# Dilated attention with row-split scores, and sums of squares from two float32r products

**Trace summary.** One profiled execution on the slowest core, in us unless ns is written; L12 is line 12 of the kernel. 1 busy time (PEld: TensorE's weight loads), 2 busy tenths in 40 slices (PEclk: granted clock), 3 DMA queues, 4 the chain that ended last, 5 costly groups with the idle time before them and its releaser, 6 DMA issues.

```text
span 2250.1 us, 39099 instructions
## 1 busy us (share of the span) xinstructions
PE 2195.8 (98%) x13971; PEld 1964.5 (87%) x13971; DVE 1650.3 (73%) x1920; ACT 1246.0 (55%) x1666; POOL 716.0 (32%) x547
## 2 busy tenths in 40 slices
PE   8999998999999999999999999999999999998998
PEld 6888998888888899899888888999888888887887
DVE  7876887887787667666887787644887688686873
ACT  5654654665665444454665466454665466445662
POOL 3431662442342211211343243200342244222432
PEclk9999999999999999999999999999999999999999
DMA  6665743665566544444466566544566566533662
GB/s 202 195 205 185 240 157 96 185 202 183 183 188 210 168 151 148 143 147 149 150 194 210 162 190 212 161 137 135 163 192 200 165 193 203 170 105 115 193 212 96
DMA packets 371155, 387.89 MB, mean 172 GB/s; under 512 B 11334, under 2 KB 366031, under 8 KB 371056
## 3 DMA queue, kind: packets, MB, share of 16 engines
q1 hardware_dynamic: 357104, 369.14, 52.7%
q10 hardware_dynamic: 13952, 17.41, 2.4%
HBM read 376.02 MB, written 10.49 MB: 172 GB/s over the span
## 4 chain that ended last, share of the span: by engine, by line
PE 84%; DVE 7%; issue 3%; ACT 2%; POOL 2%; ACTq 0%; DMA 0%; POOLq 0%; DVEq 0%
PE ps L789 42%; PE ps L790 22%; PE ps L743 3%; PE ps L745 3%; PE ps L744 3%; DVE wlo L1584 2%; DVE xg L1602 1%; PE ps L946 1%; PE ps L833 1%; PE ps L900 1%; PE ps L835 1%; PE ps L834 1%; PE ps L764 1%; PE ps L766 1%; PE ps L765 1%
## 5 line engine op out<-in xcount | busy, mean ns | idle before, releaser
L789 PE MATMUL ps<-xg,whi 128*128 128x512 f32 x2816 | 986.7, 395 | 10.2 <-DVE xg L1602 6.5
L1584 DVE TENSOR_TENSOR wlo<-raw,whi 128x1024 fp32r<-128x1024 f32 (+2 forms) x652 | 901.0, 1397 | 124.9 <-ACT whi L1213 124.8
L1213 ACT ACTIVATE whi<-raw 128x1024 fp32r<-128x1024 f32 (+2 forms) x652 | 720.9, 1114 | 229.8 <-PE ps L790 146.5
L790 PE MATMUL ps<-xg,wlo 128*128 128x256 f32 x2816 | 786.8, 279 | 0.0
L789 PEld LDWEIGHTS ps<-xg,whi 128*128 128x128 f32 x2816 | 528.5, 188 | 136.7 <-issue 8.3
L790 PEld LDWEIGHTS ps<-xg,wlo 128*128 128x128 f32 x2816 | 531.9, 189 | 0.2
L789 PE MATMUL ps<-hT,whi 128*128 128x512 f32 x1408 | 488.5, 392 | 0.0
L790 PE MATMUL ps<-hT,wlo 128*128 128x256 f32 x1408 | 393.5, 280 | 0.0
L789 PEld LDWEIGHTS ps<-hT,whi 128*128 128x128 f32 x1408 | 264.2, 188 | 58.4
L2113 POOL TENSOR_TENSOR gate_r<-gate,r 128x512 f32<-128x512 f32 x88 | 189.5, 2153 | 296.2 <-DVE gate L1662 296.2
L790 PEld LDWEIGHTS ps<-hT,wlo 128*128 128x128 f32 x1408 | 264.4, 188 | 0.0
(11 more groups left out here) (254 smaller groups left out, 3094.2 us busy)
## 6 DMA issues: line engine op xcount, KB each, us to landing
raw<-in_ffn_w_in SPq DMA_DIRECT2D x352, 512.0 KB, 3.5
raw<-in_ffn_w_out SPq DMA_DIRECT2D x64, 768.0 KB, 5.0
raw<-in_ffn_w_out SPq DMA_DIRECT2D x64, 640.0 KB, 5.0
raw<-in_w_kv SPq DMA_DIRECT2D x48, 512.0 KB, 4.3
raw<-in_a_w_in SPq DMA_DIRECT2D x32, 512.0 KB, 4.5
raw<-in_b_w_q SPq DMA_DIRECT2D x24, 512.0 KB, 3.9
raw<-in_sb_w_qkv SPq DMA_DIRECT2D x24, 512.0 KB, 4.2
bias_by_distance<-bias_rows ACTq DMA_DIRECT2D x12, 768.0 KB, 4.7
```

The source lines that it names most:

```text
L789: nc.tensor.matmul(out, whi[:, par, w], both, start=first and k == 0, stop=False)
L790: mm = nc.tensor.matmul(out[:, 0:T], wlo[:, par, w], both[:, 0:T], start=False, stop=last and k == total - 1)
L1213: nc.scalar.activation(whi[:, par, off:off + size], raw[:, 2 * par + half, :size], ACT.Copy).then_inc(hi_done, 1)
L1584: nc.vector.tensor_tensor(wlo[:, par, off:off + size], raw[:, 2 * par + half, :size], whi[:, par, off:off + size].bitcast(F32), ALU.subtra ...
```

**Starting point.**

| what | value |
|---|---|
| time, median of 3 executions | 2254.9 us (2251.91 to 2255.04) |
| the profiled execution's own time | 2251.88 us |
| its span in the trace | 2250.1 us, granted TensorE clock 0.993 |
| busy over the span | PE 98%, PEld 87%, DVE 73%, ACT 55%, POOL 32% |
| 760 to 1052 us (292 us) | PE 288.16, DVE 201.06, ACT 143.01, POOL 57.14 us busy; DMA share 0.49 |

**Reference program.**

```python
def _rms(x, gain):
    y = x * lax.rsqrt(jnp.mean(x * x, axis=-1, keepdims=True) + EPS)
    return y * gain

# _shared_kv: keys and values of the three groups
kv = (_rms(x, kv_norm) @ w_kv).reshape(bsz, seq, 2, B_GROUPS, B_HEADS, B_HEAD_DIM)
k, v = _rms(kv[:, :, 0], k_gain[:, None, :]), kv[:, :, 1]

# _dilated_attention
q = (h @ w_q).reshape(bsz, seq, B_GROUPS, B_HEADS, B_HEAD_DIM)
q = _rms(q, q_gain[:, None, :]) * (B_HEAD_DIM ** -0.5)
for g, (window, dil) in enumerate(((128, 1), (512, 4), (2048, 16))):   # per block of 128 queries
    s = einsum('birhd,bjrhd->bhrij', qb, kb) + bias[g]                 # masked outside the band
    lse = logsumexp(s)
    o_g = einsum('bhrij,bjrhd->birhd', exp(s - lse), vb)
o = sum over g of softmax_g(lse) * o_g
out = o @ w_o
```

**Patch.** Queries are kept once, without zero halves. The scores of a head contract over the 64 rows of its own head only. In group 1 the two heads of each pair change places (the weights' columns are reordered before the launch), so that for any head group 1 lies in the other row half than groups 0 and 2; the matmuls of groups 0 and 1 are issued in turn, each into its own bank. The squares move from GpSimd to ScalarE, twice: in float32 and rounded to float32r. VectorE subtracts the two, and TensorE sums both parts with float32r products. On ScalarE and VectorE the new steps stand between the two halves of the weight split.

```diff
-    dl_q = sb("dl_q", [P, GROUPS, 2, 2 * T], F32, region)
+    dl_q = sb("dl_q", [P, GROUPS, 2 * T], F32, region)
+    dl_sq_hi = sb("dl_sq_hi", [P, 2 * T], F32R, region)
+    dl_sq_lo = sb("dl_sq_lo", [P, 2 * T], F32R, region)
+    dl_blk = sb("dl_blk", [P, P], F32R, region)
+    def dl_scores(keys):
+        at0 = 0 if keys == T else T
+        return ps[:, DL_BANK:DL_BANK + GROUPS, at0:at0 + keys]
+    def dl_rows(a, g):
+        odd = (a + (g == SWAPPED)) % 2
+        return slice(HD * odd, HD * (odd + 1))
 # TensorE, sums of squares
-                    pe.wait_ge(dl_sqd, n + 1)
+                    pe.wait_ge(dl_sqlo, n + 1)
...
-                    nc.tensor.matmul(ps[:, BANK_SUM, :], const("blk64"), dl_sq[:, :], start=True, stop=True).then_inc(dl_ss, 1)
+                    nc.tensor.matmul(ps[:, BANK_SUM, :], dl_blk[:, :], dl_sq_hi[:, :], start=True, stop=False)
+                    nc.tensor.matmul(ps[:, BANK_SUM, :], dl_blk[:, :], dl_sq_lo[:, :], start=False, stop=True).then_inc(dl_ss, 1)
 # TensorE, scores
-                    for tile, keys in ((1, T), (0, P)):
-                        for g in range(GROUPS):
-                            mm = nc.tensor.matmul(dl_blocks(dl_ps, keys)[:, g, :], dl_q[:, g, a % 2, first + P * tile:first + P * (tile + 1)],
-                                                  dl_k[:, u % 2, g, first:first + keys], start=True, stop=True)
+                    for groups in ((0, SWAPPED), (2,)):
+                        for tile, keys in ((1, T), (0, P)):
+                            for g in groups:
+                                rows = dl_rows(a, g)
+                                mm = nc.tensor.matmul(dl_scores(keys)[:, g, :], dl_q[rows, g, first + P * tile:first + P * (tile + 1)],
+                                                      dl_k[rows, u % 2, g, first:first + keys], start=True, stop=True,
+                                                      tile_position=(rows.start, 0))
 # ScalarE
+            def squared(t):
+                n = dl_qk_number(t)
+                act.wait_ge(evac_done, st["fill"] + t + 3)
+                if n:
+                    act.wait_ge(dl_sqlo, n)
+                    act.wait_ge(dl_ss, n)
+                nc.scalar.activation(dl_sq[:, :], dl_t[:, t % 2, :], ACT.Square)
+                nc.scalar.activation(dl_sq_hi[:, :], dl_t[:, t % 2, :], ACT.Square).then_inc(dl_sqd, 1)
...
+                    split_high(n + 2, (n + 2) // 2, n % 2, kinds[n + 2], (0,))
...
-                    split_high(n + 2, (n + 2) // 2, n % 2, kinds[n + 2], (0, 1) if t else (1,))
+                    if not dl_slot(t)[2]:
+                        squared(t)
+                    split_high(n + 2, (n + 2) // 2, n % 2, kinds[n + 2], (1,))
 # VectorE, queries
-                        for odd in range(2):
-                            rows = slice(HD * odd, HD * (odd + 1))
-                            op = nc.vector.scalar_tensor_tensor(dl_q[rows, g, odd, :], dl_t[rows, slot % 2, :], q_gain[rows, g:g + 1],
-                                                                dl_rr[rows, :], ALU.mult, ALU.mult)
+                        op = nc.vector.scalar_tensor_tensor(dl_q[:, g, :], dl_t[:, slot % 2, :], q_gain[:, g:g + 1],
+                                                            dl_rr[:, :], ALU.mult, ALU.mult)
 # VectorE, slot loop
-                    split_low(n + 2, (n + 2) // 2, n % 2, kinds[n + 2], (0, 1) if t else (1,))
+                    split_low(n + 2, (n + 2) // 2, n % 2, kinds[n + 2], (0,) if t else ())
+                    if not values:
+                        s = dl_qk_number(t)
+                        dve.wait_ge(dl_sqd, s + 1)
+                        if s:
+                            dve.wait_ge(dl_ss, s)
+                        nc.vector.tensor_tensor(dl_sq_lo[:, :], dl_sq[:, :], dl_sq_hi[:, :].bitcast(F32), ALU.subtract).then_inc(dl_sqlo, 1)
+                    split_low(n + 2, (n + 2) // 2, n % 2, kinds[n + 2], (1,))
 # GpSimd
-            nc.gpsimd.memset(dl_q[:, :, :, :], 0.0).then_inc(dl_zero, 1)
...
-                    nc.gpsimd.tensor_tensor(dl_sq[:, :], dl_t[:, t % 2, :], dl_t[:, t % 2, :], ALU.mult).then_inc(dl_sqd, 1)
```

More of the change, by code:

```diff
@@ L46 @@
 QKV = GROUPS * HEADS * HD
+SWAPPED = 1
 A_HEADS = 8
@@ L495, in build_program @@
     q_gain_ready = sem("q_gain_ready")
-    dl_sqd, dl_ss, dl_ln, dl_rrd, dl_qkd = [sem(n) for n in ("dl_sqd", "dl_ss", "dl_ln", "dl_rrd", "dl_qkd")]
+    dl_sqd, dl_sqlo, dl_blkr, dl_ss, dl_ln, dl_rrd, dl_qkd = [sem(n) for n in ("dl_sqd", "dl_sqlo", "dl_blkr", "dl_ss", "dl_ln", "dl_rrd", "dl_qkd")]
     dl_bias_in0, dl_bias_in1 = [sem(n) for n in ("dl_bias_in0", "dl_bias_in1")]
@@ L499, in build_program @@
         sem(n) for n in ("dl_scored", "dl_biased", "dl_neg", "dl_exp", "dl_rd", "dl_sc0", "dl_sc1")]
-    dl_turned, dl_PTd, dl_pv, dl_ohi, dl_zero = [sem(n) for n in ("dl_turned", "dl_PTd", "dl_pv", "dl_ohi", "dl_zero")]
+    dl_turned, dl_PTd, dl_pv, dl_ohi = [sem(n) for n in ("dl_turned", "dl_PTd", "dl_pv", "dl_ohi")]
     DL_UNIT = 3 * GROUPS
@@ L942, in steps @@
                     n = dl_qk_number(slot)
-                    pe.wait_ge(dl_sqd, n + 1)
+                    pe.wait_ge(dl_sqlo, n + 1)
                     if n:
                         pe.wait_ge(dl_ln, n)
-                    nc.tensor.matmul(ps[:, BANK_SUM, :], const("blk64"), dl_sq[:, :], start=True, stop=True).then_inc(dl_ss, 1)
+                    else:
+                        pe.wait_ge(dl_blkr, 1)
+                    nc.tensor.matmul(ps[:, BANK_SUM, :], dl_blk[:, :], dl_sq_hi[:, :], start=True, stop=False)
+                    nc.tensor.matmul(ps[:, BANK_SUM, :], dl_blk[:, :], dl_sq_lo[:, :], start=False, stop=True).then_inc(dl_ss, 1)
                 for two in dl_due(point, DL_PV):
@@ L1429, in dil @@
                     n = st["base"] + t
+                    split_high(n + 2, (n + 2) // 2, n % 2, kinds[n + 2], (0,))
                     if t == 0:
-                        split_high(*ahead_of(st, 0, 0), (0,))
                         stage_norm("dil")
-                    split_high(n + 2, (n + 2) // 2, n % 2, kinds[n + 2], (0, 1) if t else (1,))
+                        nc.scalar.activation(dl_blk[:, :], const("blk64"), ACT.Copy).then_inc(dl_blkr, 1)
+                    if not dl_slot(t)[2]:
+                        squared(t)
+                    split_high(n + 2, (n + 2) // 2, n % 2, kinds[n + 2], (1,))
                 else:
@@ L1881, in steps @@
                     for tile, keys in ((1, T), (0, P)):
-                        nc.vector.tensor_tensor_reduce(dl_blocks(S, keys), dl_blocks(dl_ps, keys), dl_bias[:, hd % 2, :, T - keys:T],
+                        nc.vector.tensor_tensor_reduce(dl_blocks(S, keys), dl_scores(keys), dl_bias[:, hd % 2, :, T - keys:T],
                                                        1.0, -3.0e38, ALU.add, ALU.max, dl_max[:, hd % 2, tile:tile + 1]).then_inc(dl_biased, 1)
@@ L1888, in dil @@
             dve.wait_ge(q_gain_ready, 1)
-            dve.wait_ge(dl_zero, 1)
             stage_norm("dil", lambda: split_low(*ahead_of(st, 0, 0), (0,)))
@@ L2167, in dil @@
             st = stages["dil"]
-            nc.gpsimd.memset(dl_q[:, :, :, :], 0.0).then_inc(dl_zero, 1)
             for point in range(2 * DL_TICKS):
-                t, half = divmod(point, 2)
                 for hd in dl_due(point, DL_SCALE):
@@ L2234, with swapped_heads @@
 ]
+def swapped_heads(w):
+    w = np.array(w)
+    at0 = SWAPPED * HEADS * HD
+    group = w[..., at0:at0 + HEADS * HD]
+    w[..., at0:at0 + HEADS * HD] = group.reshape(*group.shape[:-1], HEADS // 2, 2, HD)[..., ::-1, :].reshape(group.shape)
+    return w
 def kernel(**inputs):
@@ L2242 @@
     arrays = {name: np.ascontiguousarray(inputs[name]) for name in INPUTS}
+    for name in ("b_w_q", "w_kv"):
+        arrays[name] = swapped_heads(arrays[name])
     arrays["consts"] = constants()
```

**After the run.** Run time went down by 0.7%.

The changed kernel takes 2240.8 us (median of 5 executions, 2236.5 to 2241.6) against 2254.9 us before: 14.1 us less, a ratio of 0.993 with a 95% interval of 0.9916 to 0.9944. The forecast was 2236 us in a range of 2226 to 2249 us.

What follows compares the result with a forecast made beforehand. The prediction took TensorE to bound the dilated-attention stage. Sums 14 us plus scores 11 us gave 25 us, less 4 us of waiting and perhaps 2 us of softmax chain: net about 20 us, 2236 us, range 2226 to 2249.

Steps and rivals of the forecast that it cites:

- TensorE as the bound of the stage: Dilated-attention stage, about 760 to 1052 us: TensorE busy 288 of 292 us, so columns removed count almost in full.
- The sums, 14 us less 4 us of waiting: Sums of squares: float32r pairs replace float32 products, some 0.6 us less, 24 times: 14 us; new waits take 4 us.
- The wait of 0.1 to 0.2 us feared at each new sum: Evacuation, split and subtraction before each sum: 2.9 us against 2.9 us of products, a tie; 4 us of waiting.
- two thirds, about 1.5 us, 0.7 us less for 16 heads: 11 us: Each head's scores, 2.20 us: groups 0 and 1 run together in overlapping row halves, group 2 alone; 11 us less.
- The softmax chain that "may eat 2 us more": Softmax chain between heads in the dilated-attention stage: may cost 2 us more of the gain.
- The way to slower: Scores and sums: row halves run serially, every sum waits 1 us; about 10 us more, 2265 us; slower given 0.08.

**Why the prediction was right in direction and range, and where it missed.**

The forecast was 2236 us, 19 us less than before; the kernel took 2240.8 us, 14.1 less. The main cause of the gain is the sums of squares, not the scores: with the score products put back over all 128 rows (without the queries' zero halves) and the new sums kept, the kernel still took 2244.4 us against 2256.6 us for the kernel before on the same chip, and the stage of the dilated attention took 308.4 us, 11.7 us less than the 320.1 us before; with both changes it took 305.4 us, 14.7 us less. Costs below are costs in TensorE's stream: the time by which a block shifts the projection products behind it.

TensorE as the bound of the stage: right. The stage became 14.7 us shorter, and what the score, sum and transpose blocks no longer took from TensorE's stream adds up to 14.7 us.

The sums, 14 us less 4 us of waiting, so 10 us: measured 11.8 us. The net was near, by a wrong account and so partly by luck. The forecast put a float32 sum at 1.13 us, the length of its row, and its replacement at 0.46 us, a shift. In the stream a sum mostly cost 1.06 to 1.12 us before and costs 0.54 to 0.56 us now. Part of the 1.06 us was a wait that the forecast did not see: GpSimd's square ended just after TensorE came for it. With the squares on ScalarE but still one float32 product, the sum cost 0.86 us, as did a sum of the kernel before whose square was in time. The steady sums thus gain 0.2 us from an earlier operand and 0.3 us from the float32r pair; over the stage this is 5.2 us and 6.6 us.

The wait of 0.1 to 0.2 us feared at each new sum: it did not come as a steady cost. The chain of evacuation, squares and subtraction was a tie with TensorE as forecast (a subtraction that begins at 865.63 lasts 0.69 us and ends 0.08 us before TensorE's sum at 866.40), but a tie on the good side: 21 of the 24 sums began 0.12 us behind the product before them. Only the first two stood for long (they cost 1.26 and 1.97 us; the second waited for ScalarE, which had not yet read the first), and before the change the first had cost 2.29 us. The wait rows of both kernels show it; the kernel before, then the changed one (engine and line waited <- by whom: us in total, times, longest):

```profile
PEld ps L946 <- POOL sq L2180: 3.8, 12, 1.4
...
PE ps L946 <- POOL sq L2180: 1.2, 1, 1.2
```

```profile
PEld ps L962 <- DVE dl_sq_lo L1943: 2.3, 3, 1.5
...
PE ps L962 <- ACT newton L1420: 1.3, 1, 1.3
...
PE ps L990 <- DVE dl_max L1913: 0.9, 3, 0.3
PE ps L962 <- DVE dl_sq_lo L1943: 0.5, 1, 0.5
```

The scores, "two thirds, about 1.5 us, 0.7 us less for 16 heads: 11 us": this is the step that failed, by its size. The halves do overlap: with all groups in one half a head took 2.35 us of the stream, with group 1 in the other half 1.70 us. But the forecast scaled the row's length, 2.20 us, where the stream lost only 1.96 us, and it took the change between full-height and row-split products as free. It costs 0.39 us per block: issuing every head's scores twice added 1.31 us per head, less than the 1.70 us of the first copy. That it is the change of row height that costs this is the reading that fits; the runs show that it is paid once per row-split block. So 1.96 became 1.31 plus 0.39, and an unhindered head gains 0.26 us. All 16 heads gained 4.6 us instead of 11 us. The Trainium skill ("TensorE: Matmul & The Clock Gate", the section on packing small matmuls) says that products in different row groups run concurrently; the 0.65 us hidden agree. By the Trainium skill's span model for packed products, in the same section, one product's duration and about 4 ns for each further tile, a head's block would take an estimated 1.3 us (two thirds of 1.96 us and some nanoseconds); the measured 1.70 us is longer by the 0.39 us of the change, and the measurement decides.

The softmax chain that "may eat 2 us more": right, and found. The transposes cost 1.7 us more, since TensorE now comes to them before VectorE has added the bias to the next head's scores; with the scores over all 128 rows this wait was gone (12.1 us, as before, against 13.8 us). Net, the row split brought about 3 us.

The way to slower (halves one after another, each sum waited for by 1 us): neither happened, by the 0.65 us hidden in each head and the 21 of 24 sums without a wait.

**What to carry to other kernels.**

Price a block by how far it shifts the work behind it, not by the length of its row, and look whether that shift holds a wait for its operand: here an operand that came a tenth of a microsecond late made up a fifth of a sum's cost (1.06 us instead of 0.86 us). Row-split products among full-height ones pay to get in and out, 0.39 us here, so they belong in long blocks (a second copy of a head's scores behind the first added only 1.31 us); in short ones the price took more than half of the 0.65 us that the overlap hid. Where a chain of several engines stands right behind TensorE's faster part, as the bias and the transposes here, part of the gain turns into a wait there.

**What the runs showed of the hardware.**

A 512-column product in float32 costs TensorE's stream 0.86 us, two such products in float32r 0.45 to 0.56 us, at a granted clock of 1.00 in this stage (the 2.4 GHz level).

GpSimd and VectorE slow each other. In the kernel before, 20 of the 24 squares took 1.95 us beside two of VectorE's weight splits; the three that had no split beside them took 1.35 us. Of the two splits, 3.20 us together at 862.69, the one that was running when the square began kept its 1.22 us and the next took 2.07 us. GpSimd's spans are rough in this profile, VectorE's the firmer sign. Without squares on GpSimd the mean of the splits over the stage fell from 1432 to 1227 ns. The Trainium skill ("GPSIMD Engine Reference", Specifications) says that the two share their way into SBUF, with contention for VectorE instructions of two SBUF inputs, such as this subtraction; the trace agrees. The rows are those of the kernel before and of the changed one, grouped by line and form over the stage:

```profile
L1584 DVE TENSOR_TENSOR wlo<-raw,whi 128x1024 fp32r<-128x1024 f32 x79 | 110.1, 1432 | 18.4 <-ACT whi L1213 18.4
```

```profile
L1617 DVE TENSOR_TENSOR wlo<-raw,whi 128x1024 fp32r<-128x1024 f32 x80 | 97.1, 1227 | 24.7 <-ACT whi L1233 24.7
```

VectorE was not the bound, so that the shorter splits saved time by themselves is not shown. The same contention stretched the square for which TensorE waited at 864.76: at 1.35 us, an estimate from the shortest squares, it would have ended at 864.20. It is not the only reason for late squares: the three of 1.35 us came late as well, one of them begun at 833.08 behind GpSimd's softmax scaling, and their sums cost 1.19 us.
